# Encoder step on one core: mixing stage written out, gate panels three blocks ahead, the RNN's product first

## The chip, the cores and the metric

One core of a Trainium2 chip runs one inference step of a streaming encoder layer. The metric is the device time of one execution in microseconds (us), lower is better; timed runs are given by their median. The engines are TensorE (PE; its weight loads are PEld), VectorE (DVE), ScalarE (ACT), GpSimd (POOL) and SyncE (SP), which here only issues DMAs.

## The reference

Two request groups share the weights: 1024 prompt tokens and 8 x 16 sample tokens, 1152 columns in all (`TOK`), each 1024 wide (`D`, 8 chunks of 128). Cut to what matters here:

```python
h = modulate(rms_norm(x, norm1), sh1, sc1)
q, k, v, fl, xb, gb = split(h @ w_in)
o_a = fox_attention(q, k_all, v_all, logf_all, P)
o_b, new_buf, h_last = rglru_branch(xb, gb, conv_buf, h0, p)   # conv, two block-diagonal gates, scan, gelu
g_a, g_b = split(sigmoid(h @ w_gate + b_gate), 2)
mix = g_a * (o_a @ w_pa) + g_b * (o_b @ w_pb)
x = x + g1 * (mix @ w_out)
x = x + g2 * hier_moe(modulate(rms_norm(x, norm2), sh2, sc2))  # 32 experts, top 2
# in rglru_branch, per channel:
r, i = sigmoid(xr @ w_r + b_r), sigmoid(xr @ w_i + b_i)
a = exp(-8 * r * softplus(-lambda)); b = sqrt(1 - a*a) * i * xc
h = scan(a, b); y = h * gelu(gb)
```

## The kernel before

**Layout.** Activations stand transposed: 8 chunks of 128 channels by 1152 columns. The columns are cut into `G3` = 3 groups of `NG` = 384. `SEQ` = 1024, `CH` = 8, `P` = 128. Every large product is a `product3`: the 32-bit operand x is split into a high part (ScalarE's copy into fp32r) and a low part (x minus the high part, `lo_of`), and for each of 8 chunks TensorE does high x low, low x high, high x high, that is 24 matmuls of 128x128 by 384 columns. A "panel" is one 1024x128 slice of a weight matrix: 512 KB, loaded into `wm[q]`, split into `wmh[q]` and `wml[q]`.

**RNN stage.** Eight blocks of 128 channels, m = 0 to 7 (m = 2i + j; the sets j = 0 and 1 alternate). TensorE's `step(new, old)` projects block m's x-branch (`xb`, PSUM banks 0 to 2), does gate products 0 and 1 of block m-1, projects the first third of `gb`, does gate product 2, and the rest of `gb` (banks 3 to 5). `gates(i, j, n)` are 2 matmuls of plain fp32 for r and i, which the profile shows as 4; n = 0 and 2 write banks 6 and 7 and n = 1 banks 0 and 1, so n = 2 waits for the first two sigmoids. ScalarE's `gates` does six sigmoids, then Exp, Tanh, Sqrt, each with a table load where the table changes; it waits first for the scan of the block before, since `rr`, `ii` and `Rr` are there once. VectorE's `conv` and `recur` do the convolution, the scan, two copies into `hc`, and y (`obT`, semaphores `y_made0` and `y_made1`). GpSimd makes the low parts of the x and g panels (`split_x`).

**Mixing stage.** For each column group n and each block of 128 output channels, four panels in the order q = 0 to 3: gate a and gate b (of `w_gate`, times h), `oa` (of `w_pa`, times the attention's output), `ob` (of `w_pb`, times y). Set j of four PSUM banks serves every second block. The loops are hardware loops (`Fori`) over pairs of blocks. Each `wm[q]` has one buffer: it is reloaded when TensorE has done panel q of the block (`wm_mm{q}`), so the reload has the time of the three other panels. Orders written by hand:
- SyncE: panels 0 and 1 of block 0 when the last xb and gb products are done; then, after all of y and the tails, panel 2, the attention's output of group 0 (`oa`, 1.5 MB, L959), panel 3. At a new group the `oa` load goes behind panel 2. In group 2 it also loads half of `w_out` (2 MB, L985) behind the first block's panels and modulation rows behind the next three.
- ScalarE (L1261 high parts, L1281 gate sigmoids, L1299/L1302 high parts of `oa` and of y): the high parts of panels 0 and 1 of block 0 before the last RNN block's `gates`; then `hrow` (a row copy of the transposed `hc`) and four output DMAs; panel 2; at every group all of `oa`'s and y's high parts, then the blocks.
- VectorE (L338 low parts, L1534 products with the gates): two low parts before `recur` of the last block, `oa` and y low parts at each group's start, then the blocks.
- GpSimd: adds the two products (L1073) and stores them to `mix_d` (L1077). `tm`, the products' tiles, and `sg`, the sigmoids, lie in `mixtmp`.
- TensorE: the gate products of block 7 (L1762), all waits for the RNN stage, gate panels of block 0, the transposes of `hc` (L1831), `oa`, `ob`, and on.

**Behind it** stands a barrier between program blocks, then the output stage (which loads `mix_d` tile by tile), then the MoE stage, written out over 32 experts, whose weights are loaded by SyncE after the output stage's last rows are out.

The lines before the change that set the start of mixing on TensorE:

```python
for s, k in (("xb_ev1", 16), ("gb_ev1", 12), ("sig", 6 * CH)):
    e.wait_ge(sem(s), k)
for n in range(G3):
    if n == 0:
        chunk(0, 0, 0, True)
        e.wait_ge(sem("hrow"), 1)
        chunk(0, 0, 1)
    with e.Fori(0 if n else 1, CH // 2) as i:
        for j in range(2):
            chunk(n, i, j)
```

Of the kernel before, what the change touches and what calls it, by code (L numbers as in the profile page):

```python
# [9 lines left out]
F32R = mybir.dt.float32r  # L10
# [3 lines left out]
P = 128  # L14
D = 1024
# [47 lines left out]
def trunk(nc, a, o):  # L63

    (y_p, y_s, k_p, v_p, lf_p, cv_p, h_p, k_s, v_s, lf_s, cv_s, h_s) = o
    with ExitStack() as ctx:
# [69 lines left out]
        kTs = sb("kTs", [P, CH, SMP])  # L136
# [68 lines left out]
        Fp, onesw = (t[:].rearrange("p c n -> p (c n)")[0:H, :] for t in (qTs, kTs))  # L205
# [51 lines left out]
        BANK = (0, 2, 1, 3)  # L257
        sg = [[view(mixtmp, 1536 * s + NG * k, NG) for k in range(2)] for s in range(2)]
        tm = [[view(mixtmp, 1536 * s + NG * (2 + k), NG) for k in range(2)] for s in range(2)]
# [558 lines left out]
        with nc.Block() as block:  # L818
# [3 lines left out]
            def _(e):  # L822
# [130 lines left out]
                def panel(n, m, q):  # L953
                    w, off = ((w_gate, 0), (w_gate, D), (w_pa, 0), (w_pb, 0))[q]
                    e.dma_start(wm[q], w[:, :, bass.ds(m * P + off, P)]).then_inc(sem(f"wm_in{q}"), 16)
# [4 lines left out]
                for q, s in enumerate(("xb_mm", "gb_mm")):  # L960
                    e.wait_ge(sem(s), CH * 3)
                    panel(0, 0, q)
                for j in range(2):
                    e.wait_ge(sem(f"y_made{j}"), CH // 2)
                    e.wait_ge(sem(f"tails{j}"), CH)
                for q in (2, 3):
                    panel(0, 0, q)
                    if q == 2:
                        group(0)
                for n in range(G3):  # L970
                    if n:
                        for q in range(4):
                            e.wait_ge(sem(f"wm_mm{q}"), n * CH)
                            panel(n, 0, q)
                            if q == 2:
                                group(n)

                    def panels4(m):
                        for q in range(4):
                            e.wait_ge(sem(f"wm_mm{q}"), n * CH + m)  # L980
                            panel(n, m, q)
                    early = ((G1, 2), (A2, 4), (B2, 3)) if n == G3 - 1 else ()
                    if early:
# [12 lines left out]
            def _(e):  # L996
# [69 lines left out]
                pads(CH // 2 - 1, 1)  # L1066

# [15 lines left out]
            def _(e):  # L1083
# [140 lines left out]

                def step(new, old, more=True):

                    if new:
# [11 lines left out]
                        if more:  # L1239
                            split_x(0, m + 1)  # L1240
                    if old:
                        gates(*old)
# [15 lines left out]
                def split_m(q, m):  # L1258

                    e.wait_ge(sem(f"wm_in{q}"), m * 16 + 16)  # L1260
                    act(wmh[q], wm[q], ACT.Copy).then_inc(sem(f"wm_hi{q}"), 1)  # L1261
                split_m(0, 0)
                split_m(1, 0)
                step(None, (CH // 2 - 1, 1))

# [8 lines left out]
                split_m(2, 0)  # L1274

                def gate(n, i, j, q):
                    m = n * CH + i * 2 + j
                    e.reg_mov(count, m + 1)
                    e.wait_ge(sem("hrow"), 1)
                    e.wait_ge(sem(f"wm_mm{q}"), count)  # L1280
                    act(sg[j][q], PS[:, 4 * j + BANK[q], 0:NG], ACT.Sigmoid, bias=pT[:, bass.ds(i * 2 + j, 1), R_BG + q]).then_inc(sem("sg"), 1)  # L1281

                def chunk(n, i, j, more=True):

                    m = n * CH + i * 2 + j
                    split_m(3, m)
                    e.wait_ge(sem(f"mixd{j}"), n * CH // 2 + i)
                    gate(n, i, j, 0)
                    if more:
                        split_m(0, m + 1)  # L1290
                    gate(n, i, j, 1)
                    if more:
                        split_m(1, m + 1)
                        split_m(2, m + 1)
                for n in range(G3):

                    e.wait_ge(sem("oa_in"), n * 16 + 16)
                    for c in range(0, CH, 2):
                        act(oah[:, c:c + 2, :], oa[:, c:c + 2, :], ACT.Copy).then_inc(sem("oa_hi"), 1)  # L1299
                    e.wait_ge(sem("wm_mm3"), n * CH) if n else e.wait_ge(sem("y_made1"), CH // 2)  # L1300
                    for c in range(0, CH, 2):
                        act(obh[:, c:c + 2, :], obT[:, c:c + 2, n * NG:(n + 1) * NG], ACT.Copy).then_inc(sem("ob_hi"), 1)  # L1302
                    last = n == G3 - 1
                    with e.Fori(0, CH // 2 - last) as i:
                        for j in range(2):
                            chunk(n, i, j)
                chunk(G3 - 1, CH // 2 - 1, 0)
                chunk(G3 - 1, CH // 2 - 1, 1, False)
# [4 lines left out]
            def _(e):  # L1313
# [205 lines left out]
                def split_m(q, m):  # L1519

                    e.wait_ge(sem(f"wm_hi{q}"), m + 1)
                    lo_of(nc.vector, wml[q], wm[q], wmh[q]).then_inc(sem(f"wm_lo{q}"), 1)
                split_m(0, 0)
                split_m(1, 0)
                recur(CH // 2 - 1, 1)

                split_m(2, 0)

                def gated(n, i, j, q):

                    m = n * CH + i * 2 + j
                    e.wait_ge(sem("sg"), m * 2 + q + 1)
                    e.wait_ge(sem(f"wm_mm{q + 2}"), m + 1)
                    tt(tm[j][q], PS[:, 4 * j + BANK[q + 2], 0:NG], sg[j][q], ALU.mult).then_inc(sem(f"mixd{j}" if q else "mixp"), 1)  # L1534

                def chunk(n, i, j, more=True):

                    m = n * CH + i * 2 + j
                    split_m(3, m)
                    if more:  # L1540
                        split_m(0, m + 1)
                        split_m(1, m + 1)
                    e.wait_ge(sem(f"mix_st{j}"), (n * CH // 2 + i) * 16)
                    gated(n, i, j, 0)
                    if more:
                        split_m(2, m + 1)
# [1007 lines left out]
```

## Time and profile before

| | us |
|---|---|
| median of 3 timed runs (2259.91 to 2262.49) | 2260.43 |
| the profiled execution | 2261.42 |
| its span in the profile | 2259.7 |
| TensorE busy (matmuls) | 2019.6 (89%) |
| VectorE / ScalarE / GpSimd busy | 1293.2 / 1080.5 / 358.3 |
| mixing stage, first to last panel product | 978.8 to 1398.9 |
| panels: low parts by VectorE, 96 of 1225 ns | 117.3 |
| panels: high parts by ScalarE, 96 of 1061 ns | 101.7 |
| gate sigmoids of mixing, 48 of 566 ns | 27.2 |

All times of rows are counted from the span's start. Matmuls are pipelined: a matmul's row shows 334 ns while the next begins 173 ns after it, so TensorE's speed is read from counts over a stretch, and its holes from the idle time in brackets behind a row ("<-" names what ended it). The engines' busy shares are means over stages with different bounds. A wait for several semaphores is put down to the one that came last.

### The profile page before, as it was taken

To read this page: it belongs to the slowest core of one execution; us is meant where nothing else is said; L and a number is where in the kernel's file an instruction comes from. 1 tells how busy PE (TensorE), PEld (TensorE's weight loads), DVE (VectorE), ACT (ScalarE), POOL (GpSimd) and SP (SyncE) were. 2 spreads that over 40 slices of the span, in tenths; PEclk is the share of its full clock that TensorE was granted. 3 is DMA by queue.
4 is the path that set the end of the run, shared out by engine and by line. 5 is a ranking of instruction groups with operands and counts; after the bars stand their busy time and mean duration, and the time that the engine had idled before them with its cause. 6 is when DMAs were issued, how large, how long until landed. Compare 5 with 4: busy or idle time off the path is not lost. (4 is left out here: it accounts for less than half of the span.)

```text
span 2259.7 us, 30801 instructions
## 1 busy us (share of the span) xinstructions
PE 2019.6 (89%) x11801; PEld 1731.4 (77%) x11801; DVE 1293.2 (57%) x1733; ACT 1080.5 (48%) x1408; POOL 358.3 (16%) x277
## 2 busy tenths in 40 slices
PE   5999999999987999969999997994799999999960
PEld 2887777777655999959999997784688888888850
DVE  3523565555553355553343432435689888888847
ACT  3322444443334355564343432321578778777743
POOL 1000000000001122100010010330113222222114
PEclk8999999999989999989999998996799999999985
DMA  7213111134288111134454763533699999999955
GB/s 253 94 59 100 56 58 58 58 99 133 84 269 247 34 37 39 40 94 137 143 158 142 217 171 99 158 110 121 239 380 378 376 382 389 394 384 380 381 212 195
DMA packets 247444, 415.70 MB, mean 184 GB/s; under 512 B 23687, under 2 KB 187143, under 8 KB 221730
## 3 DMA queue, kind: packets, MB, share of 16 engines
q1 hardware_dynamic: 234402, 383.23, 49.2%
q0 software_dynamic: 11008, 24.20, 2.9%
q10 hardware_dynamic: 1920, 6.70, 0.7%
q8 instruction: 76, 1.25, 0.2%
q14 instruction: 38, 0.31, 0.0%
HBM read 382.65 MB, written 45.66 MB: 190 GB/s over the span
## 5 line engine op out<-in xcount | busy, mean ns | idle before, releaser
L338 DVE TENSOR_TENSOR ew_lo<-region,ew_hi 128x2048 fp32r<-128x2048 f32 x192 | 432.3, 2286 | 33.0 <-ACT ew_hi L2071 32.1
L2071 ACT ACTIVATE ew_hi<-region 128x2048 fp32r<-128x2048 f32 x192 | 368.1, 1918 | 116.7 <-DMA region<-in_w 115.3
L338 DVE TENSOR_TENSOR wm_lo<-weights,wm_hi 128x1024 fp32r<-128x1024 f32 x96 | 117.3, 1225 | 231.9 <-ACT wm_hi L1261 231.9
L1261 ACT ACTIVATE wm_hi<-weights 128x1024 fp32r<-128x1024 f32 x96 | 101.7, 1061 | 236.9 <-DMA weights<-in_w_gate 112.3
L2483 PE MATMUL PS<-ew_lo,xT_hi 128*128 128x512 f32 x512 | 203.2, 397 | 8.1 <-issue 8.0
L2485 PE MATMUL PS<-ew_hi,xT_hi 128*128 128x512 f32 x512 | 200.7, 392 | 0.0
L2484 PE MATMUL PS<-ew_hi,xT_lo 128*128 128x512 f32 x512 | 200.3, 391 | 0.0
L1345 DVE CUSTOM_DVE_ANT_0 region<-PS,region 128x896 f32<-128x896 f32 (+7 forms) x128 | 91.9, 755 | 144.2 <-PE PS L1583 144.2
L1105 ACT ACTIVATE region<-region,small 128x896 f32<-128x896 f32 (+7 forms) x128 | 98.8, 772 | 118.3 <-DVE small L1345 118.3
L345 PE MATMUL PS<-h_lo,wx_hi 128*128 128x384 f32 x384 | 133.1, 347 | 3.1 <-POOL wx_lo L338 3.1
L345 PE MATMUL PS<-h_lo,wm_hi 128*128 128x384 f32 x384 | 128.3, 334 | 1.4 <-issue 1.4
L346 PE MATMUL PS<-h_hi,wx_lo 128*128 128x384 f32 x384 | 128.9, 336 | 0.0
L347 PE MATMUL PS<-h_hi,wx_hi 128*128 128x384 f32 x384 | 128.8, 335 | 0.0
L347 PE MATMUL PS<-h_hi,wm_hi 128*128 128x384 f32 x384 | 128.3, 334 | 0.0
L346 PE MATMUL PS<-h_hi,wm_lo 128*128 128x384 f32 x384 | 128.3, 334 | 0.0
L2483 PEld LDWEIGHTS PS<-ew_lo,xT_hi 128*128 128x128 f32 x512 | 97.0, 189 | 29.7 <-issue 10.4
L1970 POOL DMA_INDIRECT y_d<-weights,dest x32 | 70.7, 2208 | 264.4 <-ACT weights L2094 264.4
L2485 PEld LDWEIGHTS PS<-ew_hi,xT_hi 128*128 128x128 f32 x512 | 96.7, 189 | 20.6
L2484 PEld LDWEIGHTS PS<-ew_hi,xT_lo 128*128 128x128 f32 x512 | 96.8, 189 | 19.3
L2509 PE MATMUL PS<-ew_lo,hhT_hi 128*128 128x512 f32 x256 | 103.4, 404 | 6.1 <-DVE ew_lo L338 6.1
L1965 POOL DMA_INDIRECT weights<-h_d,rows x32 | 63.8, 1994 | 249.9 <-PE PS L2476 202.3
L2511 PE MATMUL PS<-ew_hi,hhT_hi 128*128 128x512 f32 x256 | 101.0, 394 | 0.0
(377 smaller groups left out, 4793.8 us busy)
## 6 DMA issues: line engine op xcount, KB each, us to landing
region<-in_w SPq DMA_DIRECT2D x192, 1024.0 KB, 7.8
weights<-in_w_gate SPq DMA_DIRECT2D x48, 512.0 KB, 4.2
region<-in_w_mod SPq DMA_DIRECT2D x20, 1024.0 KB, 7.4
weights<-in_w_in SPq DMA_DIRECT2D x36, 512.0 KB, 4.0
weights<-in_w_pa SPq DMA_DIRECT2D x24, 512.0 KB, 3.8
weights<-in_w_pb SPq DMA_DIRECT2D x24, 512.0 KB, 3.8
region<-y_d SPq DMA_DIRECT2D x18, 512.0 KB, 6.4
region<-F_d SPq DMA_DIRECT2D x16, 512.0 KB, 6.1
```

Of the source, the lines that this page charges most:

```text
L338: return eng.tensor_tensor(lo, x, hi.bitcast(F32), ALU.subtract)
L345: mm(out, lh(c), rl(c), start=c == 0, stop=False)
L346: mm(out, ll(c), rh(c), start=False, stop=False)
L347: last = mm(out, lh(c), rh(c), start=False, stop=c == CH - 1)
L1105: act(sP[g % 2][hh][:, 0:n], sP[g % 2][hh][:, 0:n], ACT.Exp, scale=-1.0, bias=mn[:, u:u + 1], accum_out=ls[:, u:u + 1]).then_inc(sem(f"exp ...
L1261: act(wmh[q], wm[q], ACT.Copy).then_inc(sem(f"wm_hi{q}"), 1)
L2071: act(ewh[u], ew[u], ACT.Copy).then_inc(sem(f"eu_hi{u}"), 1)
L2483: mm(out, lh(c), ewl[u][:, c, :], start=first and c == 0, stop=False)
L2484: mm(out, ll(c), ewh[u][:, c, :], start=False, stop=False)
L2485: last = mm(out, lh(c), ewh[u][:, c, :], start=False, stop=end and c == 3)
L2509: mm(out, hhTh[:, c, :], ewl[u][:, q, :], start=c == 0, stop=False)
L2511: last = mm(out, hhTh[:, c, :], ewh[u][:, q, :], start=False, stop=c == 3)
```

## The change

Six things change together.
1. **One order, written out.** `mix_order` lists the 96 panels as (kind, x, q), with x = 8n + block, and all engines walk through it; no loops remain in the stage. With `LEAD` = 3 the gate panels of blocks 0 to 2 come first, then for each x: `ob` x, the two gate panels of x + 3, `oa` x.
2. **Slots.** `wm` gets a fifth slot in `kTs` (raw and low part) and `region4` (high part). The first six panels use slots 0, 1, 4, 0, 1, 4; after that `ob` has slot 0, `oa` slot 1, gates slots 2 and 3. `sg` holds the sigmoids of four blocks; `tm` moves to `kTs` and `qTs`. PSUM: gates in banks 2 to 5, `ob`/`oa` in 0, 1, 6, 7.
3. **The RNN's last gates at once.** TensorE does gate products 0 and 1 of block 7, panel 0, gate product 2, panels 1 to 4, the `hc` transposes, panel 5. ScalarE splits panel 0 ahead of block 6's `gates`, and nothing between block 7's gelus and its sigmoids.
4. **First panels' parts.** Panel 0: high ScalarE, low GpSimd. Panels 1 and 2: both parts on VectorE, before `recur` of block 7. Panel 3: both on GpSimd. Panels 4 and 5: high ScalarE, low GpSimd.
5. **Two panels ahead.** ScalarE and VectorE split panel k + 2 in front of their own work on panel k. The high parts of y come before block x = 8n, those of `oa` behind the gate panel that follows it.
6. **SyncE** issues in the list's order, `oa`'s group load ahead of the `oa` panel, the load of `w_out` behind the `oa` panel of x = 16, the modulation rows behind x = 17, 18, 19.

The core of the diff:

```diff
-        wm = [view(WR, 2048 * q, CH, P) for q in range(4)]
-        wmh = [part(f"wm_hi{q}", "weights", 2048 * q + 1024, CH, P) for q in range(4)]
-        wml = [part(f"wm_lo{q}", "weights", 2048 * q, CH, P) for q in range(4)]
+        kT_lo = nc.alloc_sbuf_tensor_at("kT_lo", [P, D], F32R, offset=at["kTs"])[:, :].rearrange("p (c n) -> p c n", c=CH)
+        wm = [view(WR, 2048 * s, CH, P) for s in range(4)] + [kTs]
+        wmh = [part(f"wm_hi{s}", "weights", 2048 * s + 1024, CH, P) for s in range(4)] + [part("wm_hi4", "region4", 2368 + 2 * TOK, CH, P)]
+        wml = [part(f"wm_lo{s}", "weights", 2048 * s, CH, P) for s in range(4)] + [kT_lo]
         oa = view(R4, 0, CH, NG)
         oal = part("oa_lo", "region4", 0, CH, NG)
         oah, obh = part("oa_hi", "region4", CH * NG, CH, NG), part("ob_hi", "region4", 2 * CH * NG, CH, NG)
         obl = part("ob_lo", "region3", 0, CH, TOK)
-        BANK = (0, 2, 1, 3)
...
+        LEAD = 3
+        XS = G3 * CH
+        mix_order = [("gate", x, q) for x in range(LEAD) for q in range(2)]
+        for x in range(XS):
+            mix_order.append(("ob", x, 1))
+            if x + LEAD < XS:
+                mix_order += [("gate", x + LEAD, 0), ("gate", x + LEAD, 1)]
+            mix_order.append(("oa", x, 0))
+        first_slots = (0, 1, 4, 0, 1, 4)
+        mix_slot = [first_slots[k] if k < 2 * LEAD else {"ob": 0, "oa": 1, "gate": 2 + q}[kind] for k, (kind, x, q) in enumerate(mix_order)]
+        mix_turn = [mix_slot[:k].count(mix_slot[k]) for k in range(len(mix_order))]
+        mix_place = {what: k for k, what in enumerate(mix_order)}
+        def panel_bank(k):
+            kind, x, q = mix_order[k]
+            return (2 + 2 * (x % 2) + q) if kind == "gate" else (0, 6)[x % 2] + q
+        def panel_used(k):
+            return sem(f"wm_mm{mix_slot[k]}"), mix_turn[k] + 1
...
+                early = {2 * CH + 1: (G1, 2), 2 * CH + 2: (A2, 4), 2 * CH + 3: (B2, 3)}
+                for k in range(2 * LEAD):
+                    panel_in(k)
+                for x in range(XS):
+                    panel_in(mix_place["ob", x, 1])
+                    if x + LEAD < XS:
+                        for q in range(2):
+                            panel_in(mix_place["gate", x + LEAD, q])
+                    if x % CH == 0:
+                        group(x // CH)
+                    panel_in(mix_place["oa", x, 0])
+                    if x == 2 * CH:
                         e.dma_start(wo[0], w_out[:, :, 0:512]).then_inc(sem("early_in"), 16)
                         e.wait_ge(sem("mod_st"), 16 * 8)
-                    for m, (dst, piece) in enumerate(early, 1):
-                        panels4(m)
-                        mod_load(e, dst, piece, "early_in")
-                    with e.Fori(1 + len(early), CH) as m:
-                        panels4(m)
+                    if x in early:
+                        mod_load(e, *early[x], "early_in")
...
+                def split_m(k):
+                    e.wait_ge(sem(f"wm_hi{mix_slot[k]}"), mix_turn[k] + 1)
+                    lo_of(e, wml[mix_slot[k]], wm[mix_slot[k]], wmh[mix_slot[k]]).then_inc(sem(f"wm_lo{mix_slot[k]}"), 1)
+                split_m(0)
+                e.wait_ge(sem(f"wm_in{mix_slot[3]}"), mix_turn[3] * 16 + 16)
+                e.tensor_copy(wmh[mix_slot[3]], wm[mix_slot[3]]).then_inc(sem(f"wm_hi{mix_slot[3]}"), 1)
+                for k in (3, 4, 5):
+                    split_m(k)
...
                             split_x(0, m + 1)
+                        else:
+                            split_m(0)
...
+                e.wait_ge(sem("scan"), CH - 1)
+                for n in range(G3):
+                    last_gates(n)
+                e.wait_ge(sem("sig"), 6 * CH)
+                act(Rr, rr, ACT.Exp, scale=sp8[:, CH - 1:CH]).then_inc(sem("decay"), 1)
+                e.wait_ge(sem("decay"), CH)
+                act(rr, rr, ACT.Tanh, scale=sp4[:, CH - 1:CH]).then_inc(sem("tanh"), 1)
+                e.wait_ge(sem("tanh"), CH)
+                act(rr, rr, ACT.Sqrt).then_inc(sem("root"), 1)
+                split_m(4)
+                for k in range(3):
+                    put_gate(k)
+                split_m(5)
+                split_ob(0)
+                put_gate(3)
+                split_m(6)
+                put_gate(4)
...
+                split_m(7)
+                put_gate(5)
+                for k in range(2 * LEAD, len(mix_order)):
+                    kind, x, q = mix_order[k]
+                    if (kind, q) == ("gate", 0) and x % CH == LEAD - 1:
+                        split_ob(x // CH)
+                    if k + 2 < len(mix_order):
+                        split_m(k + 2)
+                    if kind == "gate":
+                        put_gate(k)
+                    if (kind, q) == ("gate", 0) and x % CH == LEAD:
+                        split_oa(x // CH)
...
+                e.wait_ge(sem("y_made0"), CH // 2)
+                for k in (1, 2):
+                    e.wait_ge(sem(f"wm_in{mix_slot[k]}"), mix_turn[k] * 16 + 16)
+                    copy(wmh[mix_slot[k]], wm[mix_slot[k]]).then_inc(sem(f"wm_hi{mix_slot[k]}"), 1)
+                    split_m(k)
+                recur(CH // 2 - 1, 1)
+                split_ob(0)
+                split_m(6)
+                split_m(7)
...
+                gates(CH // 2 - 1, 1, 0)
+                gates(CH // 2 - 1, 1, 1)
+                panel(0)
+                gates(CH // 2 - 1, 1, 2)
+                for k in range(1, 2 * LEAD - 1):
+                    panel(k)
+                e.wait_ge(sem("h_cp"), 2 * CH)
+                for jj in range(2):
+                    e.wait_ge(sem(f"tails{jj}"), CH)
+                for c in range(CH):
+                    last = tr(PS[0:36, 6 + c // 4, (c % 4) * P:(c % 4 + 1) * P], hc[:, c, :], ident[:])
+                last.then_inc(sem("hc_ps"), 1)
+                for k in range(2 * LEAD - 1, len(mix_order)):
+                    panel(k)
```

## Rows read from the trace of the kernel before

**Rows 1.** Stretches: us; busy (count) PE, PEld, DVE, ACT, POOL; PEclk; DMA; GB/s.

```profile
200.00:600.00 400.00, 383.61 (x2859) 305.88 (x2859) 232.33 (x597) 165.26 (x391) 38.07 (x28) 1.00 0.22 69
...
966.70:1009.60 42.90, 21.10 (x94) 17.01 (x92) 25.53 (x30) 26.27 (x31) 0.00 (x0) 0.80 0.35 105
1009.60:1398.90 389.30, 387.76 (x2232) 386.80 (x2232) 148.42 (x155) 139.64 (x163) 36.02 (x46) 1.00 0.53 154
...
1144.00:1276.00 132.00, 132.00 (x763) 132.00 (x763) 51.28 (x55) 44.92 (x54) 12.50 (x16) 1.00 0.53 160
```

**Rows 2.** Waits of TensorE, 966 to 1420: us in total, times, longest.

```profile
PE PS L345 <- POOL mt_lo L338: 17.0, 1, 17.0
...
PE PS L345 <- DVE wm_lo L338: 3.4, 3, 1.9
```

**Rows 3.** TensorE in order of time: start, us, instruction, [idle before].

```profile
957.12 1.45 PE L1762 MATMUL PS<-region,weights 128*128 128x384 f32 x4
966.73 2.74 PE L1762 MATMUL PS<-region,weights 128*128 128x384 f32 x8
974.52 2.93 PE L1762 MATMUL PS<-region,weights 128*128 128x384 f32 x4 [5.05 <-ACT weights L1212]
978.81 0.41 PE L345 MATMUL PS<-h_lo,wm_hi 128*128 128x384 f32 x1 [1.36 <-issue]
...
989.80 1.05 PE L1831 MATMUL PS<-ident,hc 128*36 128x128 f32 x8 [2.41 <-DVE hc L1501]
1001.97 0.66 PE L345 MATMUL PS<-oa_lo,wm_hi 128*128 128x384 f32 x1 [11.11 <-DVE oa_lo L338]
```

**Rows 4.** ScalarE in order of time.

```profile
951.91 1.28 ACT L1211 ACT_TABLE_LOAD   x1 [0.78 <-PE PS L1762]
...
979.97 1.26 ACT L1217 ACTIVATE weights<-weights,sp 128x1152 f32<-128x1152 f32 x1
...
999.99 3.04 ACT L1299 ACTIVATE oa_hi<-region 128x768 fp32r<-128x768 f32 x4 [3.81 <-DMA region<-oa_d]
...
1268.81 3.05 ACT L1299 ACTIVATE oa_hi<-region 128x768 fp32r<-128x768 f32 x4 [3.21 <-DMA region<-oa_d]
...
1278.66 1.06 ACT L1261 ACTIVATE wm_hi<-weights 128x1024 fp32r<-128x1024 f32 x1 [2.44 <-DMA weights<-in_w_gate]
```

**Rows 5.** VectorE in order of time, block 6's scan and two low parts.

```profile
968.05 2.56 DVE L1498 TENSOR_TENSOR_SCAN region<-weights 128x1152 f32<-128x1152 f32 x1
...
972.05 2.35 DVE L338 TENSOR_TENSOR wm_lo<-weights,wm_hi 128x1024 fp32r<-128x1024 f32 x2
```

**Rows 6.** SyncE's queue in order of time: start, us to issue.

```profile
950.62 16.68 SPq L955 DMA_DIRECT2D weights<-in_w_gate  x2
...
991.57 0.58 SPq L959 DMA_DIRECT2D region<-oa_d  x1
...
1260.54 0.37 SPq L955 DMA_DIRECT2D weights<-in_w_pa  x1
...
1265.11 0.58 SPq L985 DMA_DIRECT2D region<-in_w_out  x1
1268.91 4.48 SPq L955 DMA_DIRECT2D weights<-in_w_gate  x2
```

**Rows 7.** GpSimd: subtraction in the RNN stage (ns min/median/max), and a memset.

```profile
L338 POOL TENSOR_TENSOR wx_lo<-weights,wx_hi x11: 2385/2933/3222, 794.0 to 943.2; 128x1024 fp32r<-128x1024 f32 x11
...
L451 POOL MEMSET mixtmp<- 128x1024 f32 x1 | 1.0, 951 | 0.1
```

**Rows 8.** DMA: panel load (KB, us to landing); instruction queue, 200 to 600.

```profile
weights<-in_w_gate SPq DMA_DIRECT2D x46, 512.0 KB, 4.4
...
q8 instruction: 23, 0.38, 0.4%
```

**Rows 9.** TensorE's waits for issue in MoE: whole span, then 1620 to 2020.

```profile
PE PS L2483 <- issue: 8.0, 10, 2.4
...
PE PS L2483 <- issue: 1.7, 5, 0.5
```

More of the change, by code:

```diff
@@ L963, in _, with panel_in @@
[L963 to L983, printed above, removed]
+                def panel_in(k):
+                    kind, x, q = mix_order[k]
+                    if mix_turn[k]:
+                        e.wait_ge(sem(f"wm_mm{mix_slot[k]}"), mix_turn[k])
+                    elif mix_slot[k] < 2:
+                        e.wait_ge(sem(("xb_mm", "gb_mm")[mix_slot[k]]), CH * 3)
+                    elif mix_slot[k] == 4:
+                        e.wait_ge(sem("qbd"), 3 * DB)
+                    else:
+                        e.wait_ge(sem("scan"), CH)
+                        e.wait_ge(sem("ri_done1"), CH // 2)
+                    w, off = {"gate": (w_gate, D * q), "oa": (w_pa, 0), "ob": (w_pb, 0)}[kind]
+                    e.dma_start(wm[mix_slot[k]], w[:, :, x % CH * P + off:(x % CH + 1) * P + off]).then_inc(sem(f"wm_in{mix_slot[k]}"), 16)
@@ L1273, in _ @@
                 e.dma_start(cv_s[0].rearrange("b k d -> (b k) d"), hrow[12:36, :]).then_inc(sem("hc_out"), 16)
[L1274 to L1308, printed above, removed]
+                split_m(7)
+                put_gate(5)
+                for k in range(2 * LEAD, len(mix_order)):
+                    kind, x, q = mix_order[k]
+                    if (kind, q) == ("gate", 0) and x % CH == LEAD - 1:
[6 more added lines that the diff above has]
+                        split_oa(x // CH)
                 e.wait_ge(sem("hc_out"), 64)
@@ L1803, in _, with panel @@
                 step((CH // 2 - 1, 1), (CH // 2 - 1, 0))
-                step(None, (CH // 2 - 1, 1))
-                def panel(n, i, j, q):
-                    m = n * CH + i * 2 + j
-                    e.wait_ge(sem(f"wm_lo{q}"), m + 1)
+                def panel(k):
+                    kind, x, q = mix_order[k]
+                    n = x // CH
+                    e.wait_ge(sem(f"wm_lo{mix_slot[k]}"), mix_turn[k] + 1)
+                    if kind == "gate" and x >= 2:
+                        e.wait_ge(sem("sg"), 2 * (x - 2) + q + 1)
+                    elif kind == "gate":
+                        e.wait_ge(sem("xb_ev1"), 4 * (CH // 2))
+                        e.wait_ge(sem("gb_ev1"), G3 * (CH // 2))
+                    elif x >= 2:
+                        e.wait_ge(sem("mixp"), x - 1) if q else e.wait_ge(sem(f"mixd{x % 2}"), x // 2)
+                    elif x:
+                        e.wait_ge(sem("hrow"), 1)
+                    else:
+                        e.wait_ge(sem("sig"), 6 * CH)
@@ L1818, in panel @@
-                    product3(PS[:, 4 * j + BANK[q], 0:NG], lambda c: wmh[q][:, c, :], lambda c: wml[q][:, c, :],
-                             lambda c: xh[:, c, :], lambda c: xl[:, c, :], ready).then_inc(sem(f"wm_mm{q}"), 1)
-                def chunk(n, i, j, first=False):
-                    e.wait_ge(sem(f"mixd{j}"), n * CH // 2 + i)
-                    for q in range(4):
-                        if first and q == 2:
-                            e.wait_ge(sem("h_cp"), 2 * CH)
-                            e.wait_ge(sem("sig"), 6 * CH)
-                            for jj in range(2):
-                                e.wait_ge(sem(f"tails{jj}"), CH)
-                            for c in range(CH):
-                                last = tr(PS[0:36, 6 + c // 4, (c % 4) * P:(c % 4 + 1) * P], hc[:, c, :], ident[:])
-                            last.then_inc(sem("hc_ps"), 1)
-                        panel(n, i, j, q)
@@ L1834, in _ @@
[L1834 to L1843 removed]
+                    xh, xl = {"gate": (hTh[:, :, cols], hTl[:, :, cols]), "oa": (oah, oal), "ob": (obh, obl[:, :, cols])}[kind]
```

135 lines of the change are left out of this document (75 added, 60 removed).

## The prediction

> **What bounds the kernel now.** I read the stages first, then what TensorE waited for, then each engine's own order of time. In the mixing stage TensorE is the bound: the stretch from 1009.6 to 1398.9 us holds 2232 matmuls in 389.3 us with a granted clock of 1.00, and VectorE, ScalarE and the DMA engines are busy for 38%, 36% and 53% of it [rows 1]. In an undisturbed stretch 763 matmuls take 132 us, 0.173 us each [rows 1]; a panel product is 24 matmuls, so 4.16 us. The reader is to see that a faster VectorE or ScalarE is worth nothing there, and that only holes in TensorE's stream are. The holes lie where the recurrent branch (RNN) ends and mixing begins: 966.7 to 1009.6 holds 42.9 us, TensorE busy for 21.1, granted clock 0.80 [rows 1]. The order of time names them: 5.0 us for block 7's sigmoids, 1.4 of issue, 2.4 for `hc` and 11.1 for the low part of `oa` [rows 3], and 3.4 for low parts of a panel in three waits [rows 2]. The longest of these three, 1.9, stands at 1009.65; the other two share 1.5 and stand where the column group changes, at 1143 and 1277. Behind mixing TensorE waits 17.0 us for the output stage's first tile [rows 2]; the change does not touch what leads there (the last product, VectorE's multiplication, GpSimd's addition, the store, the barrier, the load).
>
> **What the waits cost.** From the first gate matmul of block 7 (966.7) to the end of mixing (1398.9) pass 432.2 us. The work in it at the full clock is: gate matmuls of block 7, 2.74 us for eight and 1.45 for four (the row of block 6, undisturbed), transposes 1.05 [rows 3], 96 panels at 4.16 = 399.4; together 404.6. So 27.6 us is the most that the stretch can give. 21.9 are the five holes at the start, 1.5 the two at the column changes, and the remaining 4.2 lie in matmuls behind holes: the four of block 7 take 2.93 us instead of 1.45, and the first `oa` matmul 0.66 us, where the undisturbed ones take 0.33. The granted clock of 0.80 over these 42.9 us [rows 1] says that TensorE had 1.2 GHz in part of them, after idling, and 2.4 GHz otherwise.
>
> **The change, step by step, in the old trace's times.**
> (a) Panel 0's high part goes ahead of block 6's sigmoids on ScalarE. Its load is issued at 950.6 [rows 6] and I give it 4.0 us to ScalarE (the median over mixing is 4.4 [rows 8], with more in the queue), so ScalarE splits from 954.6 to 955.6 instead of beginning its table load at 951.9 [rows 4]. Table load 1.28, two sigmoids 1.05: the third gate product of block 6, which began at 957.12 [rows 3], can begin at 958.0. This is a new wait of 0.9 us, and everything behind it moves by 0.9: the xb/gb products end at 967.6, block 6's scan at 971.5 (before 970.6, [rows 5]).
> (b) Block 7's gate products 0 and 1 run at 967.6 to 970.4. ScalarE has no panel split between its gelus (to 969.7) and the sigmoids, and waits for the scan only: table load from 971.6, two sigmoids done at 974.0. Before, it split two panels there, with a wait for the second's load, and ended the second sigmoid when TensorE could go on at 974.5 [rows 3]. TensorE fills the gap with panel 0 (970.4 to 974.6), whose low part GpSimd made by 959; so the hole of 5.0 us is gone and gate product 2 runs to 976.0. Exp begins at 978.4 instead of 979.97 [rows 4], sqrt ends at 983.5, VectorE's scan of block 7 at 988.0, its `hc` copies at 988.3, y at 989.6 (1.4 earlier than before).
> (c) Panels 1 and 2 are split by VectorE: loads issued at 967.8 and 968.2, landed by 971.9 and 973.5, VectorE free at 973.1. A copy of 128x1024 between SBUF tiles isn't in the trace; its bounds are half and the whole of the subtraction's 1.23 [rows 5]. At the upper end the low parts are ready at 975.6 and 977.9, needed at 976.0 and 980.2: hidden at either end, behind panel 0 and gate 2. Without that cover a panel would cost its 2.5 us. VectorE is free again when Exp ends (979.7).
> (d) Panel 3 reloads slot 0 after panel 0: issued 974.7, landed 978.8; copy and subtraction on GpSimd. GpSimd's copy of this size isn't shown; below by its memset of that size, 0.95, above by the subtraction beside a busy VectorE, 3.22 [rows 7]. I take 1.1, since it reads one tile. With 3.2 for the subtraction: ready at 983.3, needed at 984.3; at the upper end 985.3, a wait of 1.0. Panel 4 (slot 1, free at 980.2, landed 984.3, ScalarE to 985.4, GpSimd 3.2): ready 988.6, needed 988.5, a wait of 0.1. Panel 5 (slot 4, free at 984.3, landed 988.4): ready 992.7, needed 993.8 behind panel 4 and the `hc` transposes. So these hide too, but with a margin of about 1 us.
> (e) GpSimd's subtraction takes 2.385 us at least and 3.222 at most [rows 7], VectorE's 1.23. The Trainium skill (GPSIMD Engine Reference, Key points) puts VectorE at about twice as fast for elementwise work and says that the two share their SBUF interfaces when VectorE reads two inputs: by 2 x 1.23 the wait at panel 4 is zero instead of 0.1. If sharing slowed VectorE as much, by a third, its last block's `hc` would come at about 991, still ahead of 992.8.
> (f) RNN's product first: `ob` of column group 0 starts at 998.0. y is there at 989.6, ScalarE makes the high parts by 992.7 and VectorE the low ones by 994.1. Before, `oa` stood first, its load issued only at 991.6 [rows 6], after y; ScalarE got it at 999.99 [rows 4]. Now it is issued at 989.7 behind three panels and lands by 1000.7, but `oa` is not wanted before 1010.5, after ob, and gate 3's two panels. Hole of 11.1 gone, and that of 1.9.
> (g) Steady state. A slot is still reloaded once per block and has three panels (12.5 us) for it: load 4.4 [rows 8], ScalarE 1.06, VectorE 1.23, a sigmoid 0.57 in front: 7.3. SyncE issues in TensorE's order, so nothing queues ahead of its turn. At column group 1 `oa` has 12.5 us again: `oa` and one panel arrive 8.3 us after their issue (issued at 1260.54, `oa` at ScalarE at 1268.81 in group 2, [rows 4, 6]; group 1 likewise), ScalarE's chunks follow the gate at 9.8, VectorE's first low part is ready at 11.7. That wait of 0.7 disappears.
> (h) Column group 2 gets worse. The 2 MB load of `w_out` was issued at 1265.1, after the `ob` panel; it is now issued right behind the `oa` panel, and the next `ob` panel (x=17) stands behind it in SyncE's queue. In the old trace the gate panel issued at 1268.91 behind `w_out` reached ScalarE only at 1278.66 [rows 4, 6]: 5 MB in 18.1 us, the last 3 in 9.8. By this rate the new `ob` panel lands 16.5 us after the previous `oa` product, its low part is ready at 18.9 and TensorE wants it at 16.7: a wait of 2.2 us in place of 0.8. If the queue let it pass, none; the upper end, with 1.5 us more for the transfer, is 3.7.
> (i) 96 panels written out. Table loads in the loops (first turns) go, off the path. Instruction transfers: 23 on the main instruction queue [rows 8] for the 2859 written-out matmuls of the attention stretch [rows 1], 124 matmuls each, so some 19 for mixing. The written-out MoE, with the DMA engines all busy, shows 1.7 us of issue waits in 400 us [rows 9]; the attention stretch no such wait of TensorE. I take 0 and keep 2 as the upper end. The trace shows no TensorE gap at the loops' turns, so removing them gains nothing. (The Trainium skill, Runtime: NRT & Kernel Launch, Instruction fetch mechanics, says a taken branch out of the fetched window stalls; here the loop's bodies showed none of it.)
>
> **Sum.** 27.6 - 0.9 (a) - 0.1 (d) - 2.2 (h) = 24.4 us. The profiled execution took 2261.4 (span 2259.7), the median of the three timed runs is 2260.4, 0.04% lower. 2260.4 - 24.4 = 2236.0. With all new waits zero: 2232.8. With the upper ends (1.0 at panel 3, 3.7 for 2.2, 2.0 fetch): 2240.5.
>
> **Rivals.** (1) The first panels' parts come late: GpSimd or the loads of slots 0, 1 and 4, used again after only three products, miss by 2 or 3 us each, and ScalarE's order then holds the gates behind them. For it: the margin of 1 us in (d) and `oa`, panels and `hc` in one queue. Against: each has its own 12.5 us. Three such misses give 6 to 9 us: 2239 to 2246.
> (2) The steady refill is too slow: a panel split waits in front of a sigmoid that TensorE needs. It would take a chain of 12.5 instead of 7.3; at 0.5 us per block 12 us are lost: 2248.
> (3) The other side: written-out code starves TensorE. Nineteen instruction transfers at the longest issue wait in the trace, 2.4 us [rows 9], cost 46 us: 2282. It decides against the change from 24.4/19 = 1.3 us each. Against it: the attention stretch, with 23 of them, shows none.
> (4) The change removes the holes but the time does not pass on. MoE runs with the DMA engines 100% busy; if its loads ran freely, an earlier start of the rest would only wait for them: 2260. Against it: its first loads are issued after the output stage's last rows, so they move along.
>
> **How the numbers follow.** Forecast 0.73 (its own range 2232.5 to 2240.5), rival 1 0.12, rival 2 0.05, rival 3 0.03, rival 4 0.04, the rest in other small losses. The range for 8 in 10 starts at 2232 and takes in rival 1: 2232 to 2246. A measurement here tells about 0.2% (4.5 us) from no change: faster 0.92, within it 0.04, slower 0.04.
>
> **What would show it.** TensorE without a hole over 1 us from 960 to about 1270 and the clock at 1.00 throughout; a wait of about 0.9 before block 6's third gate product; panel 1 right behind gate 2; `ob` first at about 998; one wait of some 2 us in the block after column group 2 begins; mixing's last matmul near 1374.5; the 17 us behind it unchanged. Wrong would be: waits on GpSimd's `wm_lo`, issue waits spread over mixing, or a longer MoE stage.

## The result, and the profile after

The changed kernel takes 2254.75 us in the median of 9 runs (2244.79 to 2260.17), the kernel before 2262.49 in 9 runs (2259.91 to 2269.02): ratio 0.9963, 95% interval 0.995 to 0.9975. It is faster by 0.37%, about 8 us; 24.4 us were forecast, and the time lies outside the range of 2232 to 2246.

| us | before | after |
|---|---|---|
| profiled execution | 2261.4 | 2259.7 |
| span | 2259.7 | 2258.0 |
| block 7's first gate matmul to the end of mixing | 966.7 to 1398.9: 432.2 | 970.1 to 1394.7: 424.6 |
| work in it at the full clock (as in the prediction) | 404.6 | 404.6 |
| TensorE's wait behind mixing | 17.0 | 17.1 |

The stage got 7.6 us shorter, about the gain of the medians. (The profiled execution is one of the longest of the nine: it began the stage 3.3 us later, 1.0 of it by the change, and lost 2.6 behind it. A second profiled execution of the same kernel, `again` below, has a span of 2243.2 and a stage of 420.2.) So 20.0 us over the work are still there, where the prediction left 2.3 (0.1 at panel 4 and 2.2 at `ob` 17; its 0.9 of step (a) lies ahead of this stretch). The first question is where TensorE waited. Its list of waits in the stage and its order of time, of the kernel after, to be held against [rows 2] and [rows 3]:

```profile
PE PS L368 <- DVE wm_lo L361: 10.3, 5, 2.3
...
PE PS L1899 <- DVE hc L1558: 0.6, 1, 0.6
PE PS L368 <- DVE oa_lo L361: 0.6, 1, 0.6
```

```profile
960.35 1.56 PE L1822 MATMUL PS<-region,weights 128*128 128x384 f32 x4 [1.04 <-ACT weights L1243]
...
1290.46 0.62 PE L368 MATMUL PS<-ob_lo,wm_hi 128*128 128x384 f32 x1 [1.81 <-DVE wm_lo L361]
...
1365.38 0.47 PE L368 MATMUL PS<-oa_lo,wm_hi 128*128 128x384 f32 x1 [2.34 <-DVE wm_lo L361]
...
1377.75 0.45 PE L368 MATMUL PS<-oa_lo,wm_hi 128*128 128x384 f32 x1 [2.21 <-DVE wm_lo L361]
...
1388.64 0.44 PE L368 MATMUL PS<-oa_lo,wm_hi 128*128 128x384 f32 x1 [2.07 <-DVE wm_lo L361]
```

The holes of 5.0, 1.4, 11.1 and 1.9 us are gone, as forecast. In their place stand the one before block 6's third gate product (1.04), two where y is late (0.6 at `hc`, about 2 before `ob` 0), one of about 0.6 at the first group change, 1.8 at `ob` 17, and three at `oa` 21, 22 and 23, in the last 32 us of the stage. No wait for issue is among them. Behind four of the five holes of about 2 us TensorE ran at 1.2 GHz for 3.4 us, instead of at 2.4 (granted clock 0.51 in the second row below); such a stretch is called a half-clock piece from here on. The stretches (us; busy and count of PE, PEld, DVE, ACT, POOL; PEclk; DMA; GB/s) of the whole stage, of one such piece, and of the last five panels:

```profile
970.00:1394.60 424.60, 413.07 (x2326) 408.31 (x2324) 190.89 (x183) 152.33 (x182) 52.57 (x50) 0.98 0.52 153
1365.60:1369.00 3.40, 3.40 (x12) 3.40 (x12) 0.85 (x2) 1.06 (x1) 1.55 (x2) 0.51 0.29 97
...
1362.90:1394.60 31.70, 25.07 (x121) 23.78 (x120) 8.93 (x11) 5.29 (x5) 4.67 (x6) 0.89 0.27 85
```

In 3.4 us at 1.2 GHz start some 11 matmuls instead of 20: each such piece costs 1.6 us more than the hole before it. The account: three holes at the end 7.1 (2.68, 2.55 and 2.41 between two starts, less 0.17 each), 2.0 at `ob` 17, 0.8 and 2.0 at `hc` and `ob` 0, 1.0 at the group changes (0.8 of it at the first), four half-clock pieces 6.6; together 19.5 of 20.0.

**The end of the stage.** Gate panels run three blocks ahead, so the last of them belongs to x = 23 and is done after `ob` 20. From then on the list is ob 21, oa 21, ob 22, oa 22, ob 23, oa 23, over the two slots 0 and 1. Here is SyncE's queue, the kernel after (`in_w_pb` is an `ob` panel, `in_w_pa` an `oa` panel):

```profile
1346.43 0.37 SPq L988 DMA_DIRECT2D weights<-in_w_pb  x1
1358.91 0.37 SPq L988 DMA_DIRECT2D weights<-in_w_pa  x1
1363.07 0.37 SPq L988 DMA_DIRECT2D weights<-in_w_pb  x1
1371.40 0.37 SPq L988 DMA_DIRECT2D weights<-in_w_pa  x1
1375.56 0.37 SPq L988 DMA_DIRECT2D weights<-in_w_pb  x1
1382.22 0.37 SPq L988 DMA_DIRECT2D weights<-in_w_pa  x1
```

and ScalarE and VectorE on the `oa` 21 panel (two timelines):

```profile
1363.01 1.06 ACT L1258 ACTIVATE wm_hi<-weights 128x1024 fp32r<-128x1024 f32 x1 [7.67 <-DMA weights<-in_w_pa]
```

```profile
1364.10 1.23 DVE L361 TENSOR_TENSOR wm_lo<-weights,wm_hi 128x1024 fp32r<-128x1024 f32 x1 [10.71 <-ACT wm_hi L1258]
```

The load of `oa` 21 is issued at 1358.9, when `oa` 20 is done. It needs 4.1 us to land, 1.1 for the high part and 1.3 for the low one, 6.4 in all; TensorE has only `ob` 21, 4.16 us, in between. The `ob` panel behind it has some 8 us, the hole and the whole of `oa` 21, and comes in time; then `oa` 22 waits again, and `oa` 23.

**VectorE beside GpSimd.** y should have come 22.0 us after block 7's first gate matmul (989.6 against 967.6). It came at 996.85, 26.8 after it (970.08). VectorE's and GpSimd's order of time, the kernel after:

```profile
983.36 3.45 DVE L1541 SCALAR_TENSOR_TENSOR weights<-weights 128x1152 f32<-128x1152 f32 x1
986.91 1.36 DVE L1544 TENSOR_TENSOR weights<-weights 128x1152 f32<-128x1152 f32 x1
988.30 2.25 DVE L1549 TENSOR_TENSOR t<-weights,pT 128x8 f32<-128x8 f32 x1
...
993.48 2.10 DVE L1558 COPY hc<-region 128x8 f32<-128x8 f32 x1
995.50 1.35 DVE L1561 TENSOR_TENSOR region<-region 128x1152 f32<-128x1152 f32 x1
```

```profile
982.06 3.54 POOL L361 TENSOR_TENSOR wm_lo<-weights,wm_hi 128x1024 fp32r<-128x1024 f32 x1
987.47 3.06 POOL L361 TENSOR_TENSOR wm_lo<-weights,wm_hi 128x1024 fp32r<-128x1024 f32 x1 [1.87 <-ACT wm_hi L1258]
991.69 3.87 POOL L361 TENSOR_TENSOR kT_lo<-kTs,wm_hi 128x1024 fp32r<-128x1024 f32 x1 [1.16 <-ACT wm_hi L1258]
```

A product of 128x8 elements that takes 0.17 us otherwise begins at 988.30 and ends at 990.55, with GpSimd's subtraction (990.53); the copy of 128x8 ends at 995.58, GpSimd's next at 995.56. So a VectorE instruction that starts beside GpSimd's subtraction can be held until its end. The first row shows it too: GpSimd ends at 985.60, and VectorE's step ends at 986.81, 1.2 later, where it takes 1.36 otherwise. The three cost 2.1 + 2.1 + 1.9 = 6.1 us. GpSimd was slower as well: 3.54, 3.06 and 3.87 us, above the 3.22 that the prediction took as the most. The trace of the kernel before held the warning. Its VectorE, five convolution steps twice, and GpSimd:

```profile
922.98 6.81 DVE L1473 SCALAR_TENSOR_TENSOR region<-region,pT 128x1024 f32<-128x1024 f32 x5 [0.15 <-DVE region L1471]
...
952.28 4.45 DVE L1473 SCALAR_TENSOR_TENSOR region<-region,pT 128x1024 f32<-128x1024 f32 x5
```

```profile
925.82 2.39 POOL L338 TENSOR_TENSOR wx_lo<-weights,wx_hi 128x1024 fp32r<-128x1024 f32 x1 [3.19 <-ACT wx_hi L1196]
```

The first five ran beside a GpSimd subtraction of 2.39 us and took 2.36 longer than the second five, which ran alone.

### The profile page after: what moved, and what is told of

It reads as the page before. It is cut to its first block and busy times, and to the rows that moved or that the text cites. A ratio compares the mean times of both kernels' runs of the same rounds, so it can differ in the third digit from the quotient of the medians.

```text
span 2258.0 us, 30334 instructions
## 1 busy us (share of the span) xinstructions
PE 2028.9 (90%) x11801; PEld 1736.7 (77%) x11801; DVE 1312.0 (58%) x1731; ACT 1066.8 (47%) x1398; POOL 370.1 (16%) x282
## 5 line engine op out<-in xcount | busy, mean ns | idle before, releaser
L361 DVE TENSOR_TENSOR wm_lo<-weights,wm_hi 128x1024 fp32r<-128x1024 f32 x91 | 122.3, 1346 | 159.7 <-ACT wm_hi L1258 158.5
L1258 ACT ACTIVATE wm_hi<-weights 128x1024 fp32r<-128x1024 f32 x92 | 97.0, 1057 | 149.5 <-DMA weights<-in_w_pa 86.8
L369 PE MATMUL PS<-h_hi,wm_lo 128*128 128x384 f32 x368 | 122.9, 334 | 0.0
L2029 POOL DMA_INDIRECT y_d<-weights,dest x32 | 62.4, 1950 | 269.0 <-ACT weights L2153 269.0
```

Source lines behind the costliest of these rows:

```text
L361: return eng.tensor_tensor(lo, x, hi.bitcast(F32), ALU.subtract)
L369: mm(out, ll(c), rh(c), start=False, stop=False)
L1258: act(wmh[mix_slot[k]], wm[mix_slot[k]], ACT.Copy).then_inc(sem(f"wm_hi{mix_slot[k]}"), 1)
```

## Experiments

All times are medians, each beside runs of the kernel before on the same chip: 2262.26 (21 runs) for the first four kernels, 2263.29 (9 runs) for the last four. "Stage" is the time from block 7's first gate matmul to the end of mixing in the kernel's profile.

| kernel | us (runs) | ratio to before, 95% interval | stage | half-clock pieces in it |
|---|---|---|---|---|
| before | 2262.49 (9) | | 432.2 | 2 (3.4 and 13.7 us) |
| after | 2254.75 (9) | 0.9963, 0.9950 to 0.9975 | 424.6 | 4 |
| again | 2252.25 (11) | 0.9961, 0.9948 to 0.9973 | 420.2 | 2 |
| tail | 2240.59 (5) | 0.9907, 0.9890 to 0.9924 | 413.4 | 2 |
| wout | 2251.60 (6) | 0.9953, 0.9937 to 0.9970 | 419.1 | 2 |
| dve345 | 2252.36 (7) | 0.9952, 0.9937 to 0.9968 | 417.0 | 1 |
| mid0 | 2251.12 (4) | 0.9931, 0.9912 to 0.9950 | 421.3 | 2 |
| half | 2251.99 (2) | 0.9945, 0.9923 to 0.9966 | 423.9 | 3 |
| best | 2235.17 (5) | 0.9870, 0.9851 to 0.9890 | 405.3 | 0 |
| best2 | 2233.47 (4) | 0.9870, 0.9853 to 0.9887 | 405.0 | 0 |

**again**: the changed kernel, no edit.

> The changed kernel once more, timed beside the kernel before on the same chip. If the gain is what the stages show (from block 7's first gate matmul to the end of mixing 424.6 us instead of 432.2), it is 7 to 8 us again, the same holes of TensorE at the same places: about 2.3 us at oa 21, oa 22 and oa 23, 2 at ob 17, 2 at ob 0, 1 at the hc transposes and 1 before block 6's third gate product. If the small gain were chance in one profiled run, holes of this size would move about or vanish.

Measured: faster by 10 us here (0.39%), within the interval of the first comparison. The holes stand at the same places: 0.96 and 2.15 at `hc` and `ob` 0, 2.11 at `ob` 17, 2.42, 2.45 and 1.89 at `oa` 21 to 23 (between two starts). The stage is 4.4 us shorter than in the first profile, 3.3 of it from two half-clock pieces fewer: holes of the same size are followed by one in some executions and not in others. That is one source of the spread of 14 to 15 us between runs of this kernel, where the kernel before had 9 to 12. It is not the largest here: of the 14.8 us between the two spans, 4.7 lie ahead of the stage and 5.8 behind it, and why isn't shown. So one profile's span says little about a repair; the holes in its order of time and the medians do.

**tail**: other slots for the last five panels.

```diff
+        last_slots = {("oa", XS - 3): 2, ("ob", XS - 2): 3, ("oa", XS - 2): 1, ("ob", XS - 1): 0, ("oa", XS - 1): 2}
-        mix_slot = [... else {"ob": 0, "oa": 1, "gate": 2 + q}[kind] for k, (kind, x, q) in enumerate(mix_order)]
+        mix_slot = [... else last_slots.get((kind, x), {"ob": 0, "oa": 1, "gate": 2 + q}[kind]) for k, (kind, x, q) in enumerate(mix_order)]
```

> Only the slots of the last five panels change, so that each reload has three panels' time again. Theory A (the last three blocks have no gate panels left, so ob and oa alternate over slots 0 and 1, and oa's reload has one panel, 4.2 us, instead of three): the three holes of 2.2 to 2.3 us at oa 21, 22, 23 vanish, with them the half-clock stretches behind two of them (1.6 us each); 7 to 10 us less than the changed kernel, about 2246. Rival B (TensorE is starved by fetching written-out code): holes of the same sum stay or move, under 1 us gained.

Measured: 2240.59, 11.7 us less than `again`, more than expected, and the stage 413.4. The last five panels of `tail` (with a few matmuls of the one before), which took 31.7 us in the kernel after:

```profile
1362.90:1384.80 21.90, 21.90 (x127) 21.62 (x125) 6.98 (x8) 3.19 (x3) 3.17 (x5) 1.00 0.24 78
```

TensorE is busy throughout and the clock full, with the same written-out code, so rival B falls. The size is less sure than the cause: these panels take 9.8 us less than in the kernel after, the stage is 6.8 shorter than that of `again` (both have two half-clock pieces), and the medians, of 5 and 11 runs, differ by 11.7.

**wout**: the load of `w_out` two blocks earlier.

```diff
-                    if x == 2 * CH:
+                    if x == 2 * CH - 2:
                         e.dma_start(wo[0], w_out[:, :, 0:512]).then_inc(sem("early_in"), 16)
+                    if x == 2 * CH:
                         e.wait_ge(sem("mod_st"), 16 * 8)
```

> Only the 2 MB load of w_out moves, from behind the oa panel of x = 16 to behind that of x = 14. As predicted in step (h), the panel of ob 17 stands behind it in SyncE's queue: without it there the hole of 2.15 us before ob 17 vanishes, and the half-clock stretch behind it (1.6 us): 2 to 4 us less than the changed kernel, and no new hole at x = 15, since 2.5 MB land within 12 us of the 14 that there are. Rival: the hole comes from ScalarE's 3.0 us of oa splits in front of the panel's split, and stays.

Measured: the hole of 2.15 us before `ob` 17 is gone, with the half-clock piece behind it, and no new one came at x = 15. TensorE's waits for a panel's low part, five and 10.3 us in the kernel after, in `wout`:

```profile
PE PS L368 <- DVE wm_lo L361: 8.2, 4, 2.3
```

ScalarE does the same 3.0 us of `oa` splits in front of this panel's, so the rival falls. The median (0.65 us under `again`) doesn't resolve it; the stage is 1.1 us shorter than that of `again` and 5.5 shorter than that of the kernel after, with as many half-clock pieces as the former, so the hole's own price of 2 us is shown by its place in the order of time and not by the total. In the kernel after, ScalarE got `ob` 17's panel at 1288.09, 12.2 us after its issue at 1275.92:

```profile
1271.71 0.37 SPq L997 DMA_DIRECT2D region<-oa_d  x1
1272.12 0.58 SPq L988 DMA_DIRECT2D weights<-in_w_pa  x1
1272.75 2.32 SPq L1010 DMA_DIRECT2D region<-in_w_out  x1
1275.92 2.73 SPq L988 DMA_DIRECT2D weights<-in_w_pb  x1
```

```profile
1288.09 1.06 ACT L1258 ACTIVATE wm_hi<-weights 128x1024 fp32r<-128x1024 f32 x1 [2.81 <-DMA weights<-in_w_pb]
```

**dve345**: VectorE instead of GpSimd for panels 3, 4, 5.

```diff
-                e.wait_ge(sem(f"wm_in{mix_slot[3]}"), mix_turn[3] * 16 + 16)
-                e.tensor_copy(wmh[mix_slot[3]], wm[mix_slot[3]]).then_inc(sem(f"wm_hi{mix_slot[3]}"), 1)
-                for k in (3, 4, 5):
-                    split_m(k)
...
+                    if second is not None:       # in recur, ahead of the 128x8 product
+                        split_m(second)
...
+                    if third is not None:        # behind the copies into hc
+                        split_m(third)
...
-                for k in (1, 2):
+                for k in (1, 2, 3):
...
-                recur(CH // 2 - 1, 1)
+                recur(CH // 2 - 1, 1, 4, 5)
```

> GpSimd's copy and three subtractions for panels 3, 4 and 5 are given to VectorE (its low parts of panels 4 and 5 between the steps of block 7's recurrence). Theory C (a VectorE instruction that starts while GpSimd's subtraction runs has to wait for its end): the 128x8 product, the 128x8 copy and the 128x1152 product with a scalar of block 7, now 2.25, 2.10 and 3.45 us, take 0.17, 0.16 and 1.36 again; in spite of 4.4 us more work on VectorE y is done 1 to 2 us earlier, the holes at hc and ob 0 (0.95 and 2.15) shrink to under 1 us together; 0 to 4 us less than the changed kernel. Rival (the two engines only share bandwidth, and VectorE is late through its own queue): the steps stay long or y comes 4 us later, 3 us slower.

Measured, VectorE of `dve345` in order of time:

```profile
987.40 1.36 DVE L1537 SCALAR_TENSOR_TENSOR weights<-weights 128x1152 f32<-128x1152 f32 x1
...
991.84 0.16 DVE L1547 TENSOR_TENSOR t<-weights,pT 128x8 f32<-128x8 f32 x1
...
994.93 0.16 DVE L1556 COPY hc<-region 128x8 f32<-128x8 f32 x1
...
996.14 1.35 DVE L1561 TENSOR_TENSOR region<-region 128x1152 f32<-128x1152 f32 x1
```

The three steps have their old lengths, y ends at 997.5, 24.2 us after the first gate matmul (973.3) instead of 26.8, although VectorE does 4.4 us more; no hole is left at `hc` and `ob` 0. So GpSimd's work beside it was the cause, and not VectorE's own queue. Whether the two shared bandwidth or one was held, this run can't tell; `half` below does. The median (2252.36) is that of `again`: the 3.2 us by which the stage is shorter than that of `again` aren't resolved in the total.

**mid0**: panel 0's high part behind block 6's fourth sigmoid.

```diff
-                def gates(i, j):
+                def gates(i, j, between=None):
...
+                        if n == 2 and between is not None:
+                            split_m(between)
...
-                        else:
-                            split_m(0)
                     if old:
-                        gates(*old)
+                        gates(*old, 0 if new and not more else None)
```

> Only panel 0's high part moves, to between block 6's fourth and fifth sigmoid on ScalarE, where ScalarE waited 0.8 us for TensorE. Step (a) of the prediction says the 1.0 us wait before block 6's third gate product goes, and nothing else comes: 1 us less, not resolved by the median. Rival: the split ends too late there and moves the wait to the fifth sigmoid and the gelus, 0.3 to 1 us at block 7's third gate product.

Measured: TensorE's wait of 1.0 us ahead of block 6's third gate product is gone from its list; block 7's gates show none either, so the rival falls. The total doesn't resolve it, as expected.

**half**: GpSimd's three subtractions in four pieces each.

```diff
-                    split_m(k)
+                    for c in range(0, CH, 2):
+                        last = lo_of(e, wml[s][:, c:c + 2, :], wm[s][:, c:c + 2, :], wmh[s][:, c:c + 2, :])
+                    last.then_inc(sem(f"wm_lo{s}"), 1)
```

> GpSimd's three subtractions of 128x1024 for panels 3, 4 and 5 are each cut into four of 128x256. If a VectorE instruction that starts beside GpSimd's has to wait for that instruction's end, VectorE's small steps of block 7 (2.25 and 2.10 us) now take at most one piece, under 1.1 us, and the holes at hc and ob 0 shrink by 1 to 3 us together. If the engines only share bandwidth, the steps take as long as before, since the same amount is read in the same time.

Measured, VectorE and then GpSimd of `half`:

```profile
990.01 0.57 DVE L1553 TENSOR_TENSOR t<-weights,pT 128x8 f32<-128x8 f32 x1
990.62 0.67 DVE L1555 TENSOR_TENSOR weights<-weights,t 128x8 f32<-128x8 f32 x1
...
994.47 0.46 DVE L1562 COPY hc<-region 128x8 f32<-128x8 f32 x1
```

```profile
984.33 12.44 POOL L361 TENSOR_TENSOR wm_lo<-weights,wm_hi 128x256 fp32r<-128x256 f32 x8
```

The first half of the expectation holds: VectorE's steps wait for a piece only (0.57, 0.67 and 0.46 us instead of 2.25, 0.17 and 2.10), so the wait goes with the length of GpSimd's instruction. The second half failed: GpSimd now takes 12.4 us for two panels instead of 6.6, and its low parts come late: the holes at `hc` and `ob` 0 are gone, but TensorE has two in front of panels 3 and 4 instead (1.98 and 2.11 between two starts), and the stage, 423.9 us with three half-clock pieces, isn't shorter than that of `again`. Cutting GpSimd's work was no repair here; moving it was.

**best**: `tail`, `wout`, `dve345` and `mid0` together.

> All four repairs together: the slots of the last five panels, w_out's load behind x = 14, panels 3 to 5 split by VectorE, and panel 0's high part between block 6's fourth and fifth sigmoid. If the causes are these and are independent, only the two holes of about 0.9 us at the group changes stay: block 7's first gate product to mixing's end in 406 to 408 us with no half-clock stretch in it (the changed kernel: 424.2 and 419.9 in two profiles), median about 2236. If anything else held TensorE back (written-out code, time not passed on to the stages behind), the stage stays above 410 or the median above 2243.

Measured: 2235.17, 28.1 us under the kernel before beside it (`again` was 10.0 under its own). The stage of `best`:

```profile
968.40:1373.70 405.30, 405.06 (x2326) 402.26 (x2324) 190.32 (x187) 152.49 (x182) 40.81 (x46) 1.00 0.55 160
```

405.3 us for 404.6 of counted work, clock 1.00, and TensorE's list of waits from 940 to 1400 us has one entry, that behind mixing:

```profile
PE PS L369 <- POOL mt_lo L362: 17.1, 1, 17.1
```

The holes at the group changes, which I had expected to stay, are gone as well. That at the first change goes with one time, that from the issue of `oa` and its panel until ScalarE has the panel: 9.9 us and a wait of 0.8 in `mid0`, 9.7 and 0.6 in the kernel after, 9.1 and 0.2 in `dve345`, 9.0 and none in `best`. Why the loads landed sooner in the last two isn't shown.

**best2**: as `best`, with the `oa` panel loaded ahead of the group's `oa`.

```diff
-                    if x % CH == 0:
-                        group(x // CH)
+                    if x == 0:
+                        group(0)
                     panel_in(mix_place["oa", x, 0])
+                    if x and x % CH == 0:
+                        group(x // CH)
```

> As best, and at the changes to column groups 1 and 2 the oa panel is loaded ahead of the group's oa load, as in the kernel before. If the holes of 0.9 us there come from ScalarE splitting the late panel just before oa's chunks, they shrink below 0.3; at most 2 us less than best, which the medians may not resolve but the stage's length does. Rival: they come from oa's own landing, and stay.

Measured: 2233.47 and a stage of 405.0. `best` had no hole left at the group changes for it to remove (`best2` has one wait in the stage, of 0.3 us, before `ob` 0), so this tells nothing on either cause; the two kernels can't be told apart.

## Why the prediction was wrong

- **The failed step is (g)**, "A slot is still reloaded once per block and has three panels (12.5 us) for it". It holds for x up to 20. With the gates run out the order alternates between two slots, and `oa` 21, 22 and 23 had one panel's time, 4.2 us, for 6.4 us of reload: 7.1 us of holes and two of the half-clock pieces. `tail`, which changes nothing but those slots, removed the holes and is 11.7 us faster in the median. I had worked out the chain for the steady state and both group changes, and not for the end of the list, where the chain is the same and the cover is not. Rival 2 named the mechanism (a refill slower than the panels' time) and placed it in every block instead of the last three. Rival 1 didn't come: panels 1 to 5 were in time. Of the 17.7 us by which the stage exceeds what was forecast for it, this end of the list is 10.4 (7.1 and two half-clock pieces of 1.65).
- **The column change in (g) was wrong too, by a small size.** The wait of 0.7 at column group 1 was to disappear. `oa` and its panel, now issued in that order, took 9.7 us to ScalarE and not 8.3, and a wait of 0.6 stayed.
- **Steps (d) to (f), the start: right for TensorE's own order, wrong for VectorE's times.** The order of the panels came as said, and panels 1 to 5 were never late. But y came 4.8 us late. In (e) I bounded the sharing by "a third" slower, from GpSimd's side of it, and put its effect on TensorE at nothing; the rows of VectorE beside GpSimd in the old trace (6.81 against 4.45 us) would have given a wait for a whole instruction. The Trainium skill's GPSIMD Engine Reference, Key points, names the contention for VectorE instructions with two SBUF inputs or in a 2-port mode. The trace agrees for the two held steps with two inputs (3.45 and 2.25 us), and the copy was held too (2.10). The price of the hold: 0.8 and 2.0 us of holes, and one half-clock piece. `dve345` removed both holes.
- **Step (h) was right in its wait**: a hole of 2.0 us at `ob` 17 for the 2.2 forecast, by the load of `w_out` ahead of the panel, as `wout` shows; its half-clock piece was missing.
- **Step (a) was right**: a wait of 1.04 for the 0.9 forecast; `mid0` removes it.
- **Step (i) was right**: 18 instruction transfers in the stage (19 were estimated; the kernel before had 6), and no wait for issue in TensorE's list. Rival 3 is out: `best`, written out the same, leaves 0.7 us over the counted work.
- **Not in the prediction at all: what a short hole does to the clock.** I counted the slow matmuls behind the old, long holes as something to win, and priced the new holes at their length. A hole of 1.9 to 2.7 us between two starts was followed by 3.4 us at 1.2 GHz in four of five cases in the first profile and in two of five in the second; over the seven profiles that have such holes (all but `best` and `best2` of the changed ones) in 16 of 31. Holes of 1 us were not. At 1.6 us each that is 3 to 7 us in this kernel. What decides whether a hole has such a piece behind it isn't shown.
- **The ceiling was right**: 404.6 us of work predicted, 405.3 and 405.0 reached. `best`'s 2235.2 lies near the forecast of 2236.0, but for a kernel with four repairs that the prediction didn't have. Its stage is 26.9 us shorter and its median 28.1, so the gain passes on to the end and rival 4 is out too.

What would have caught the largest miss is one line: list, for every entry, how many panels lie between two uses of its slot. It is 3 or more in the middle, 2 for slots 0, 1 and 4 at the start, and 1 for the last five.

## What to carry to other kernels

When work of one kind runs ahead, it also runs out first: check each buffer's distance to its next use at the end of the list, not only in the middle, and give the last entries the buffers that the exhausted kind leaves free. Price a hole of about 2 us in a dense TensorE stream at up to twice its length (2.0 and 1.6 us here, the second in about half of the cases). Keep GpSimd's long two-input instructions away from a chain of short VectorE steps; if it must be there, its instruction's whole length can be added to a step.

## What the runs showed of the hardware

- A VectorE instruction beside a GpSimd subtraction was held until about that instruction's end: 2.25 and 2.10 us for steps of 0.17 and 0.16. With GpSimd's work in pieces of 128x256 the hold fell to 0.3 to 0.5 us and GpSimd's own time for two panels rose from 6.6 to 12.4 us. Not every one is held: the 128x1 copy at 993.41 took its usual 0.15.
- VectorE copies 128x1024 from SBUF into fp32r in 0.69 us, GpSimd in 1.05; the first lies near half the subtraction's 1.23, the second near my 1.1.
- A load issued behind larger ones of the same queue came late: `ob` 17's 512 KB, behind 2 MB (`oa` and its panel) and 2 MB more (`w_out`), took 12.2 us to reach ScalarE; the median of such loads over the stage is 4.1 to landing. Whether it waited for its turn or shared the DMA engines with them isn't told apart.
- The same program in two profiled executions differed by 14.8 us in span, 4.4 of it in this stage, 3.3 of these through the number of half-clock pieces.
